# Residual rows added by GpSimd and router logits by column halves in an output projection

## The diff under test

`added` leaves VectorE's list; `add_rows` does it first in GpSimd's round. The products of `weigh` become operations with one tensor input and per-row scalars. The logits take the router's weights as the stationary side, padded with zeros to 64 columns, alternately into the lower and upper 64 partitions of a PSUM tile; ScalarE copies the parts to SBUF (`take_parts`), between the attention half's and the convolution half's work; TensorE sums and transposes them in the next round with one product (`fold`). VectorE's round is put in another order. `MIX_PAD` moves what follows `MIX` by 256 bytes.

```diff
-        LN, LNH, WR = sb("LN", [P, 2, KC]), sb("LNH", [P, 2, KC]), sb("WR", [P, KD, NR])
+        LN, LNH, WR = sb("LN", [P, 2, KC]), sb("LNH", [P, 2, KC]), sb("WR", [P, KD, P // 2])
...
+        MIX = sb("MIX", [P, D])
+        sb("MIX_PAD", [P, P // 2])
...
+        FOLD, LTS = sb("FOLD", [P, NR]), sb("LTS", [P, P])
+        LTP, LP, RP, NP_ = HPS[:, 0], SMALL[:, 0:NR], SMALL[:, NR:NR + NEXP], SMALL[:, NR + NEXP:]
...
+                pool.memset(WR[:, :, NR:], 0.0).then_inc(preset, 1)
+                pool.tensor_tensor(FOLD[:], const("ident")[:, 0:NR], const("ident")[:, P // 2:P // 2 + NR], ALU.add).then_inc(preset, 1)
...
+                def add_rows(i, rows):
+                    pool.wait_ge(x2_half, i + 1)
+                    pool.wait_ge(x_in, i * 16 + 16)
+                    pool.sem_inc(placing, 1)
+                    pool.tensor_tensor(X2[0:rows], X2[0:rows], X[0:rows], ALU.add).then_inc(x2_ready, 1)
...
                 def round_(i):            # GpSimd
+                    if there(i - 1):
+                        add_rows(i - 1, rows_of(i - 1))
                     if there(i - 3):
                         keep_weight(i - 3)
...
+                def take_parts(i):        # ScalarE
+                    act.wait_ge(parts_done, i + 1)
+                    wait(act, logits_done, i)
+                    nc.scalar.copy(LTS[:], LTP).then_inc(parts_taken, 1)
...
                         take_att(i + 1)
+                    if there(i - 1):
+                        take_parts(i - 1)
+                    if there(i + 1):
                         take_conv(i + 1)
...
-                    stt(DEN[:], EV[:], 1.0, ZG[:], ALU.add, ALU.mult).then_inc(cstep, 1)
+                    nc.vector.tensor_scalar(DEN[:], EV[:], 1.0, ZG[:], ALU.add, ALU.mult).then_inc(cstep, 1)
...
                         weigh(i - 3)      # VectorE's round
-                    if there(i - 1):
-                        added(i - 1, rows_of(i - 1))
                     if there(i):
                         att_rest(i)
+                    if there(i - 3):
+                        rank(i - 3)
+                    if there(i + 1, TILES - 1) and not (isinstance(i, int) and i < 0):
+                        moments(i + 1)
+                    if there(i - 3):
+                        number(i - 3, rows_of(i - 3))
+                    if there(i):
+                        swish(i)
                     if there(i - 2):
                         take_logits(i - 2)
                         route(i - 2)
-                    if there(i):
-                        swish(i)
-                    if there(i - 3):
-                        rank(i - 3, rows_of(i - 3))
-                    if there(i - 2):
-                        choose(i - 2)
...
                     if there(i):
                         conv_rest(i)
+                    if there(i - 2):
+                        choose(i - 2)
...
                         products(MTH, WOH, ks, start=ks[0] == 0)     # TensorE, project
+                        if ks[0] == 0 and there(i - 2):
+                            fold(i - 2)
...
                 def logits(i):
                     pe.wait_ge(h2t_ready, i + 1)
...
+                    for k in range(KD):
+                        half = k % 2 * (P // 2)
+                        mm = nc.tensor.matmul(LTP[half:half + P // 2], WR[:, k], H2T[:, k], start=k < 2, stop=k >= KD - 2)
+                    mm.then_inc(parts_done, 1)
+
+                def fold(i):
+                    pe.wait_ge(parts_taken, i + 1)
                     wait(pe, logits_taken, i)
-                    wait(pe, kstep, i * 2 - 2)
-                    for k in range(KD):
-                        mm = nc.tensor.matmul(LP[:], H2T[:, k], WR[:, k], start=k == 0, stop=k == KD - 1)
-                    mm.then_inc(logits_done, 1)
+                    wait(pe, kstep, i * 2 - 1)
+                    nc.tensor.matmul(LP, LTS[:], FOLD[:], start=True, stop=True).then_inc(logits_done, 1)
```

More of the change, by code:

```diff
@@ L1630, in output_projection_and_routing @@
         GATE, GAIN, SHIFT, G2 = sb("GATE2", [P, 2, D]), sb("GAIN2", [P, 2, D]), sb("SHIFT2", [P, 2, D]), sb("G2", [P, D])
-        LN, LNH, WR = sb("LN", [P, 2, KC]), sb("LNH", [P, 2, KC]), sb("WR", [P, KD, NR])
-        NB, ST, CC, X = sb("NB", [P, 3, DATT]), sb("STAT", [P, 3, 2 * HEADS]), sb("CC", [P, KC, P]), sb("X3", [P, D])
+        LN, LNH, WR = sb("LN", [P, 2, KC]), sb("LNH", [P, 2, KC]), sb("WR", [P, KD, P // 2])
+        NB, ST, CC = sb("NB", [P, 3, DATT]), sb("STAT", [P, 3, 2 * HEADS]), sb("CC", [P, KC, P])
+        X = sb("X3", [P, D])
         BM, BE, BW, BT, BD, BRC = (sb("BM", [P, HEADS]), sb("BE", [P, 3, HEADS]), sb("BW", [P, 3, HEADS]), sb("BT", [P, 3, HEADS]), sb("BD", [P, HEADS]), sb("BRC", [P, HEADS]))
         BS, MV, VE, RS, YT, TH = sb("BS3", [P, 6]), sb("MV3", [P, 2]), sb("VE3", [P, 1]), sb("RS3", [P, 1]), sb("YT3", [P, KC, P]), sb("TH3", [P, KC, P])
-        MIX, MTH, MTL = sb("MIX", [P, D]), sb("MT_H", [P, KD, P], F32R), sb("MT_L", [P, KD, P], F32R)
+        MIX = sb("MIX", [P, D])
+        sb("MIX_PAD", [P, P // 2])
+        MTH, MTL = sb("MT_H", [P, KD, P], F32R), sb("MT_L", [P, KD, P], F32R)
         HA = KD // 2
@@ L1656, in output_projection_and_routing @@
         tok_ready = sem("tok_ready")
+        FOLD, LTS = sb("FOLD", [P, NR]), sb("LTS", [P, P])
         CP, TPS, HPS, OP, SMALL = ps("CP3", [P, KC, P]), ps("TPS3", [P, KD, P]), ps("HPS3", [P, KD, P]), ps("OP3", [P, D]), ps("SMALL", [P, NR + 2 * NEXP])
-        LP, RP, NP_ = SMALL[:, 0:NR], SMALL[:, NR:NR + NEXP], SMALL[:, NR + NEXP:]
+        LTP, LP, RP, NP_ = HPS[:, 0], SMALL[:, 0:NR], SMALL[:, NR:NR + NEXP], SMALL[:, NR + NEXP:]
+        parts_done, parts_taken = sem("logit_parts_done"), sem("logit_parts_taken")
         weights_in, mods_in, gain_ready, preset = sem("w3_in"), sem("mods3_in"), sem("gain3_ready"), sem("preset")
@@ L1731, in round_ @@
                         sp.dma_start(WR[:, :, 0:GROUPS], t["w_router_group"][0].rearrange("(k p) n -> p k n", p=P)).then_inc(weights_in, 16)
-                        sp.dma_start(WR[:, :, GROUPS:], t["w_router_expert"][0].rearrange("(k p) n -> p k n", p=P)).then_inc(weights_in, 16)
+                        sp.dma_start(WR[:, :, GROUPS:NR], t["w_router_expert"][0].rearrange("(k p) n -> p k n", p=P)).then_inc(weights_in, 16)
                         sp.dma_start(BR[:, 0:GROUPS], t["b_router_group"].to_broadcast([P, GROUPS])).then_inc(bias_in, 16)
@@ L1976, in gated @@
                     nc.vector.tensor_tensor(X2[0:rows], OP[0:rows], GATE[0:rows, which], ALU.mult).then_inc(x2_half, 1)
[L1978 to L1981, removed]
                 def shifted(i, rows, which):
@@ L2044, in weigh, with rank @@
                     dve.wait_ge(cstep, i * 5 + 5)
-                    nc.vector.tensor_tensor(W1[:, 1:2], W1[:, 0:1], EV[:], ALU.mult).then_inc(w_done, 1)
-                def rank(i, rows):
+                    nc.vector.tensor_scalar(W1[:, 1:2], EV[:], W1[:, 0:1], None, ALU.mult).then_inc(w_done, 1)
+                def rank(i):
                     dve.wait_ge(rank_done, i + 1)
-                    nc.vector.tensor_tensor(CNT[0:rows], CNT[0:rows], A[0:rows], ALU.add).then_inc(counted, 1)
                     nc.vector.tensor_tensor(RSEL[:], OH[:], RP[:, None, :].to_broadcast([P, 2, NEXP]), ALU.mult).then_inc(kstep, 1)
@@ L2054, in rank, with number @@
                     nc.vector.tensor_reduce(R2[:], RSEL[:], AX.X, ALU.add).then_inc(kstep, 1)
+                def number(i, rows):
+                    nc.vector.tensor_tensor(CNT[0:rows], CNT[0:rows], A[0:rows], ALU.add).then_inc(counted, 1)
                     dve.wait_ge(kstep, i * 2 + 2)
@@ L2131, in round_ @@
                         dve.wait_ge(gain_ready, 2)
-                        dve.wait_ge(preset, 5)
-                    if there(i + 1, TILES - 1):
+                        dve.wait_ge(preset, 7)
+                    if isinstance(i, int) and i < 0:
                         moments(i + 1)
@@ L2210, in turn_h2 @@
                     pe.wait_ge(h2_ready, i + 1)
+                    wait(pe, parts_taken, i)
                     for k in range(KD):
@@ L2218, in logits @@
                         pe.wait_ge(weights_in, 32)
+                        pe.wait_ge(preset, 7)
+                    for k in range(KD):
[4 more added lines that the diff above has]
+                    pe.wait_ge(parts_taken, i + 1)
                     wait(pe, logits_taken, i)
-                    wait(pe, kstep, i * 2 - 2)
-                    for k in range(KD):
-                        mm = nc.tensor.matmul(LP[:], H2T[:, k], WR[:, k], start=k == 0, stop=k == KD - 1)
-                    mm.then_inc(logits_done, 1)
+                    wait(pe, kstep, i * 2 - 1)
+                    nc.tensor.matmul(LP, LTS[:], FOLD[:], start=True, stop=True).then_inc(logits_done, 1)
                 def ranks(i, rows):
@@ L2236, in round_ @@
                         project(i)
+                    elif there(i - 2):
```

(1 more changed line is left out.)

## The computation

```python
x = x + gt1 * (jnp.concatenate([att, conv], axis=-1) @ w_out)
h2 = rmsnorm(x, g_n2) * (1 + sc2) + sh2
# router, per row of h2
lg = hf @ w_rg + b_rg                    # 4 groups
grp = jnp.argmax(lg, axis=-1)
le = (hf @ w_re + b_re)...[grp]          # 8 experts of the chosen group
top_p, top_i = lax.top_k(jax.nn.softmax(le, axis=-1), 2)
wts = p_grp * top_p / jnp.sum(top_p, axis=-1, keepdims=True)
```

## Where the time went without the edit

| what | value |
| --- | --- |
| median of the runs before | 2175.88 us (2175.57 to 2178.80) |
| the profiled execution | 2180.36 us, its span 2178.8 us |
| the stage's projection products | 926.1 to 1191.4 us of the span |
| 985 to 1155 us: PE / DVE / ACT / POOL busy | 167.05 / 160.36 / 80.86 / 97.07 us |
| granted TensorE clock there | 1.00 |
| DVE L1981, residual addition, 128x1024 | mean 1225 ns |
| DVE rank and moments (L2050 to the start of L2029; L1946 to the start of the norm) | 0.69 us and 0.85 us |
| POOL L1035, a product of 128x768 in another stage | mean 1816 ns |

### Profiler output for the unedited kernel

How to read it: one execution, slowest core, us unless ns; L and a number is a source line. 1 busy time by engine, 2 the same in 40 slices (tenths; PEclk the granted TensorE clock), 3 DMA queues, 4 the chain that set the end, 5 groups by cost and what they waited for, 6 DMA issues and landing times. The chain is left out here.

```text
span 2178.8 us, 40353 instructions
## 1 busy us (share of the span) xinstructions
PE 1983.6 (91%) x13272; PEld 1592.3 (73%) x13273; DVE 1563.6 (72%) x3053; ACT 1051.0 (48%) x2056; POOL 533.0 (24%) x571
## 2 busy tenths in 40 slices
PE   5999999998999998699999399999899998999976
PEld 3788888886787786388887378788687876778732
DVE  2648889886888887489997478565447574658757
ACT  2411111111888887244543267555536574557623
POOL 1013444331111153026554201001110101100155
PEclk9999999998999999799999599999999999999989
DMA  8787555665668578767876389974749797769968
GB/s 252 235 279 254 187 190 189 226 227 175 213 177 285 181 280 275 259 196 243 262 278 202 122 300 395 334 289 167 273 173 330 267 359 255 273 234 387 384 238 313
DMA packets 221314, 553.20 MB, mean 254 GB/s; under 512 B 28802, under 2 KB 43482, under 8 KB 219929
## 3 DMA queue, kind: packets, MB, share of 16 engines
q1 hardware_dynamic: 170891, 425.60, 56.1%
q0 software_dynamic: 25088, 75.71, 9.7%
q10 hardware_dynamic: 25239, 50.67, 6.7%
HBM read 456.95 MB, written 167.56 MB: 287 GB/s over the span
## 5 line engine op out<-in xcount | busy, mean ns | idle before, releaser
L2528 DVE TENSOR_TENSOR LO<-WIDE,HI 128x2048 fp32r<-128x2048 f32 x128 | 287.1, 2285 | 86.1 <-ACT HI L2450 86.1
L644 DVE SCALAR_TENSOR_TENSOR arena<-arena,tapw 128x512 f32<-128x512 f32 (+3 forms) x435 | 266.3, 692 | 0.0
L2450 ACT CAST HI<-WIDE 128x2048 fp32r<-128x2048 f32 x128 | 238.0, 1909 | 24.0 <-PEq L217 16.5
L2528 DVE TENSOR_TENSOR LO<-W2E,HI 128x2048 fp32r<-128x2048 f32 x64 | 143.8, 2289 | 92.8 <-ACT HI L2450 92.8
L445 POOL TENSOR_TENSOR STATS<-STATS,K 128x1 f32<-128x1 f32 x16 | 131.3, 8205 | 314.2 <-ACT H L497 314.2
L777 PE MATMUL PJ<-WIN_H,HTH 128*128 128x512 f32 x640 | 160.4, 393 | 5.3 <-ACT HTH L505 4.9
L787 PE MATMUL PJ<-WIN_L,HTH 128*128 128x512 f32 x640 | 158.7, 390 | 0.0
L781 PE MATMUL PJ<-WIN_H,HTL 128*128 128x512 f32 x640 | 158.3, 389 | 0.0
L2450 ACT CAST HI<-W2E 128x2048 fp32r<-128x2048 f32 x64 | 118.8, 1904 | 60.3 <-issue 60.3
L777 PEld LDWEIGHTS PJ<-WIN_H,HTH 128*128 128x128 f32 x640 | 118.6, 188 | 33.5 <-issue 9.0
L781 PEld LDWEIGHTS PJ<-WIN_H,HTL 128*128 128x128 f32 x640 | 120.2, 188 | 25.2
(11 more groups left out here) (366 smaller groups left out, 4500.8 us busy)
## 6 DMA issues: line engine op xcount, KB each, us to landing
WIDE<-in_w_expert_gate SPq DMA_DIRECT2D x64, 1024.0 KB, 8.2
WIDE<-in_w_expert_up SPq DMA_DIRECT2D x64, 1024.0 KB, 10.0
W2E<-in_w_expert_down SPq DMA_DIRECT2D x64, 1024.0 KB, 9.8
expert_rows<-YE ACTq DMA_DIRECT2D x40, 512.0 KB
expert_rows<-NOROWS POOLq DMA_DIRECT2D x11, 1536.0 KB, 11.7
QN<-q_rows SPq DMA_DIRECT2D x48, 256.0 KB
KN<-out_new_k_prompt SPq DMA_DIRECT2D x48, 256.0 KB, 4.9
VN<-out_new_v_prompt SPq DMA_DIRECT2D x48, 256.0 KB, 4.7
```

What stands on the lines that cost most here:

```text
L644: ins = nc.vector.scalar_tensor_tensor(out=out, in0=src, scalar=tap, in1=out, op0=ALU.mult, op1=ALU.add)
L2450: nc.scalar.copy(HI[n][:, cols], raw[n][:, cols]).then_inc(hi_ready[n], 1)
L2528: nc.vector.tensor_tensor(LO[n][:, cols], raw[n][:, cols], HI[n][:, cols], ALU.subtract).then_inc(lo_ready[n], 1)
```

## Timing with the edit

Change in run time: +0.23%.

The changed kernel takes 2182.36 us (median of 9 runs, 2179.14 to 2185.51) against 2176.38 us for the kernel before (9 runs, 2173.34 to 2180.92). The ratio is 1.0023 with a 95% interval of 1.0012 to 1.0034: slower by about 5 us by the ratio, 6.0 us by the medians. The profiled execution took 2179.57 us, its span 2177.9 us; the two profiled spans differ by less than single runs of one kernel do, so the stage is compared from inside the traces.

What follows compares the result with a forecast made beforehand. VectorE was taken to bind the round of 16.0 us, TensorE close behind; the change adds a chain through ScalarE's copy and swish. 14 rounds of +0.65 us, last rounds about even, give +9 us: 2185 us, range 2172 to 2195.

Steps and rivals of the forecast that it cites:

- The main cause: Convolution half on ScalarE: copying logit parts (0.4 us) before tanh and gain ties the round to a new chain through swish.
- The round: From one ready mix to the next: 16.65 us forecast and not 16.0, the next mix ready at 1066.7.
- The logit products: TensorE's router logits: sixteen half-width products at 64 ns, about 1.0 us, plus 0.3 us for the fold, against 1.87 us.
- Waiting for them and copying them: ScalarE before tanh: parts there near 1052.1, copy 0.4 us, tanh near 1052.6 where it started at 1051.82.
- VectorE's list from the swish to the next gate: VectorE behind swish: 11.1 us, from 10.25, with rank and moments (1.5) moved ahead, logits and route (2.44) behind.
- VectorE's shorter list: Losing the 1.2 us addition leaves VectorE about 14.8 us a round; done at 1054.2, it idles until swish near 1055.6.
- The way to the other side: ScalarE's copy costs swish nothing; VectorE's list sets the round, TensorE holding about 15.3 us: 2166 us; faster given 0.22.
- The step that failed: End of the stage: the last rounds were to be about even, beside 14 rounds of +0.65 us, +9 us.
- A step that held in part by luck: GpSimd's residual addition: near 2.4 us, from its 1816 ns for 768 elements, ending before it is missed.

## Looking back

### Why the prediction was right, and what it missed

The forecast was 2185 us, slower; the kernel took 2182.36 us against 2176.38, ratio 1.0023 [1.0012, 1.0034].

- **The main cause.** The changed kernel is slower because ScalarE copies the logit parts, just made by TensorE, ahead of the convolution half's tanh and gain, and because route now stands behind the swish that needs these. The forecast said so. Tanh starts 2.52 us after the gate (the first step of VectorE's round), not 1.81, VectorE idles 1.5 us before the swish, and the round takes 16.73 us, not 16.00. With the copy moved behind the first of four channel blocks, and nothing else, the round took 16.18 us; with the old logits put back, and so no copy, 16.02 us. So 0.55 of the 0.73 us lost is the place of the copy, 0.16 us goes with the new logits and their copy, and the rest of the change comes out even: the 1.2 us taken from VectorE buy nothing, as the chain over the swish is 16.0 us long by itself. With the copy moved the kernel took 2173.06 us, 3.8 us less than before the change; its stage was still 1.5 us longer in the trace than before, so that lead has another cause, which stays open.
- **The round was forecast at 16.65 us and measured at 16.73.** The logit products were put at 1.0 us and took 1.09. Waiting for them and copying them was to start tanh near 0.8 us later, and started it 0.71 us later. VectorE's list from the swish to the next gate was put at 11.1 us and was 11.2; that it is the same 11.2 us in four kernels with the new order, while the swish starts 4.8 to 5.5 us after the gate, is what shows the chain. That route adds to it is read from the order of the list: no run moved route alone.
- **VectorE's shorter list was forecast to end as idle time.** It did: with the addition back on VectorE the round stayed at 16.74 us and the idle time fell from 1.50 to 0.66 us. That TensorE's shorter logits gain nothing in the round also held; it waits 1.56 us for the mix, where it waited 0.3. The way to the other side, a copy that costs the swish nothing and a round of 15.3 us, did not come about, and not even without the copy: the round was then 16.02 us.
- **The step that failed is the end of the stage.** The sum was 14 rounds of +0.65 us with the last rounds about even, +9 us. The 14 rounds did lose 9.6 us, and the start of the stage 0.6. But the last two rounds and the run-out were not even: they gave back 3.5 us. Steps follow each other there without overlap, and the shorter logits save time; how much of it the new order saves was not tested. The stage loses 6.7 us, the kernel 5 to 6.
- **A step that held in part by luck.** GpSimd's addition was forecast at 2.4 us, ended before it is missed; it took 2.38 us and costs nothing in the rounds. But what it does to VectorE was not weighed. Put alone on the kernel before, it cost 1.40 us a round and 16 us in all (2192.48 against 2176.86), since a product of two single columns in SBUF was held 2.74 us beside it. With the weights in one-input forms it still cost 0.53 us a round, by a copy of four numbers held for 1.09 us. In the changed kernel these forms, products with an input in PSUM, a reduction and the moments stand beside the addition, and nothing is held in the rounds. At the end of the stage, where fewer steps stand between, the sum of the experts' counts is held for 0.97 and 1.74 us. Read so, which no run tested by itself, the order buys peace from GpSimd and pays for it with route behind the swish, which makes a chain of 16.0 us even without the copy.
- The Trainium skill, "SBUF — State Buffer", section "Who interferes with whom", says that a VectorE instruction with two SBUF inputs contends with a GpSimd instruction that reads SBUF, and that `copy` can take the shared ports as well, while one SBUF input outside the two-port modes does not contend. The traces agree on all three: 2.74 us for the product and 1.09 us for the copy of four numbers, 0.69 us unchanged for the difference of a PSUM and an SBUF tensor.

### What to carry to other kernels

When an engine works its list in order, a copy of something just made, placed ahead of other work, puts its producer on the path of that work: place it where its input has been ready for a while, here 0.7 us later, worth 0.55 us of every round. Taking work from the busiest engine gains only as much as the next chain through the loop allows; write down that chain (here from the mix over its transpose, tanh and swish to the next mix, 16.0 us) before counting the saving. Before GpSimd gets an elementwise operation, list what VectorE runs beside it: here products and sums of two SBUF tensors, and a plain SBUF copy of four numbers, were held until GpSimd's operation ended.

### What the runs showed of the hardware that was not expected

- The size of a VectorE operation does not set how long GpSimd's addition holds it: one number a partition lasted 2.74 us, four numbers 1.09 us, 32 numbers 1.74 us, each until the addition ended within 0.05 us. It goes the other way as well: in the changed kernel GpSimd's copy of two numbers, 0.18 us elsewhere, lasts 1.75 us from 1067.30 us, beside VectorE's product of 128x1536 from two SBUF tensors, and ends 0.04 us after it.
- Sixteen products of 128 columns with 64-column weights, alternating between the halves, took 1.09 us, 68 ns each, about the 64 ns of the attention's. Around them TensorE stood 0.17 us idle twice, once before and once after. The Trainium skill, "TensorEngine Tiling (Array Packing)", section "Key Properties", says that a change of the tiling mode drains TensorE; the two gaps, before and after the only half-width products of the round, agree. With them and the 0.31 us of the product that sums the parts, the 0.78 us saved on the logits is mostly spent again: 1.09 + 0.34 + 0.31 is 1.74 us against 1.87.
